# The first four loads of a decoder layer, halved by columns over two DMA queues

## What was changed

Each of the first four loads becomes two of half the columns. The first halves stay on SyncE's queue; the second halves are issued by ScalarE, behind the gain. A row of a half is 2 KB long, where it was 4 KB; the bytes are the same. The waits for these tiles ask for both halves.

```diff
+        def load_first_halves(engine, half):
+
+            cols = slice(half * HALF, (half + 1) * HALF)
+            for unit in range(2):
+                t = TILE_ORDER[unit]
+                first = unit * COLS + half * HALF
+                engine.dma_start(input_rows(t)[:, cols], x[t * P:(t + 1) * P, cols]).then_inc(x_loaded[t], 16)
+                engine.dma_start(w_raw[:, 0, unit, cols], weights[PAIRS[0], :, first:first + HALF])\
+                    .then_inc(first_loaded[unit], 16)
+
...
-            for unit in range(2):
-                load_x(TILE_ORDER[unit])
-                sp.dma_start(w_raw[:, 0, unit, :], weights[PAIRS[0], :, unit * COLS:(unit + 1) * COLS])\
-                    .then_inc(first_loaded[unit], 16)
+            load_first_halves(sp, 0)
             load_pair(1)
...
-                    act.wait_ge(first_loaded[unit], 16)
+                    act.wait_ge(first_loaded[unit], 2 * 16)
...
-                act.wait_ge(x_loaded[t], 16)
+                act.wait_ge(x_loaded[t], 2 * 16 if t > 0 else 16)
...
             act.dma_start(gpre_cols[:, :], g_pre).then_inc(gpre_loaded, 16)
+            load_first_halves(act, 1)
             input_squares(TILE_ORDER[0])
             weights_hi(0)
```

## The computation

```python
h = rmsnorm(x, g_pre)
proj = jnp.einsum('btd,de->bte', h, w_in)
xc, bg, cg, zc, q, k, v, za, ga, gb = jnp.split(proj, SPLIT_IDX, axis=-1)
...
merged = jax.nn.sigmoid(ga) * ya + jax.nn.sigmoid(gb) * yb
y = jnp.einsum('btd,de->bte', merged, w_out)
return x + rmsnorm(y, g_post)
```

## Baseline

| what | value |
|---|---|
| time, median of 3 runs | 302.2 us (301.7 to 302.31) |
| the profiled execution | 302.54 us; span 300.8 us (core 5), 298.7 to 300.8 over the cores |
| busy on core 5 | PE 96%, DVE 76%, ACT 58% |
| core 5, 0 to 8 us | DMA share 0.64, 117 GB/s, PE busy 3.73 us |
| core 5, 8 to 16 us | DMA share 0.97, 329 GB/s, PE busy 6.87 us, clock 0.79 |
| core 5, 24 to 32 us | PE busy 8.00 us |

### Its profile

The page is one execution under the profiler, slowest core; times in us unless marked ns, Lnnn a source line. Parts: engine busy times, 40 slices in busy tenths (PEclk is TensorE's granted clock), DMA queues, the critical chain, the costliest instruction groups (busy, mean ns, idle before and its releaser), DMA issues.

```text
span 300.8 us, 4379 instructions; the slowest of 8 cores (298.7 to 300.8 us)
## 1 busy us (share of the span) xinstructions
PE 289.6 (96%) x1657; PEld 253.0 (84%) x1657; DVE 229.1 (76%) x391; ACT 174.8 (58%) x293; POOL 4.8 (2%) x20
## 2 busy tenths in 40 slices
PE   4899999999999999999999999999999999999992
PEld 2779988879999999999999988888888888888881
DVE  1587747997989598989798989999995548646615
ACT  2568536546486768686666676955975443533420
POOL 1100000000000000000000000000000000000001
PEclk9799999999999999999999999999999999999998
DMA  6997662564545433334444444344468564453003
GB/s 119 303 325 270 252 200 89 163 248 150 223 158 170 139 142 139 143 139 160 147 169 169 167 157 156 142 139 145 161 255 270 169 249 150 143 212 135 0 0 141
DMA packets 8516, 51.22 MB, mean 170 GB/s; under 512 B 1328, under 2 KB 1456, under 8 KB 2864
## 3 DMA queue, kind: packets, MB, share of 16 engines
q1 hardware_dynamic: 8352, 50.95, 49.0%
q10 hardware_dynamic: 144, 0.00, 0.0%
HBM read 49.90 MB, written 1.05 MB: 169 GB/s over the span
## 4 chain that ended last, share of the span: by engine, by line
PE 85%; DVE 7%; DMA 4%; ACT 1%; issue 1%; DVEq 0%; SPq 0%; POOLq 0%; POOL 0%; ACTq 0%
PE ring_ps L348 27%; PE ring_ps L339 22%; PE ring_ps L325 15%; PE side_ps L348 7%; DMA w_raw<-weights 4%; PE ring_ps L425 3%; PE side_ps L457 3%; PE side_ps L482 2%; DVE w_lo L812 2%; PE side_ps L468 2%; DVE att L809 1%; DVE qu L812 1%; DVE kk L812 1%; PE ring_ps L391 1%; PE side_ps L382 1%
## 5 line engine op out<-in xcount | busy, mean ns | idle before, releaser
L606 ACT ACTIVATE w_hi<-w_raw 128x1024 fp32r<-128x1024 f32 x90 | 93.8, 1055 | 63.6 <-PE ring_ps L348 35.1
L812 DVE TENSOR_TENSOR w_lo<-w_raw,w_hi 128x1024 fp32r<-128x1024 f32 x90 | 108.8, 1221 | 19.0 <-ACT w_hi L606 18.3
L339 PE MATMUL ring_ps<-h_both,w_hi 128*128 128x512 f32 x192 | 69.3, 398 | 0.0
L348 PE MATMUL ring_ps<-w_hi,h_both 128*128 128x512 f32 x176 | 55.8, 392 | 0.0
L339 PE MATMUL ring_ps<-h_both,w_lo 128*128 128x256 f32 x192 | 49.8, 280 | 0.0
L325 PE MATMUL ring_ps<-h_both,w_hi 128*128 128x258 f32 x256 | 46.1, 281 | 0.0
L339 PEld LDWEIGHTS ring_ps<-h_both,w_hi 128*128 128x128 f32 x192 | 35.8, 188 | 6.5
L325 PEld LDWEIGHTS ring_ps<-h_both,w_hi 128*128 128x128 f32 x256 | 39.3, 188 | 0.3
L348 PEld LDWEIGHTS ring_ps<-w_hi,h_both 128*128 128x128 f32 x176 | 33.0, 188 | 6.8
L339 PEld LDWEIGHTS ring_ps<-h_both,w_lo 128*128 128x128 f32 x192 | 36.3, 189 | 1.3
L325 PE MATMUL ring_ps<-h_both,w_lo 128*128 128x258 f32 x128 | 36.1, 282 | 0.0
(11 more groups left out here) (122 smaller groups left out, 400.0 us busy)
## 6 DMA issues: line engine op xcount, KB each, us to landing
w_raw<-weights SPq DMA_DIRECT2D x44, 1024.0 KB, 5.1
x_rows<-x SPq DMA_DIRECT2D x2, 512.0 KB, 8.4
w_raw<-weights SPq DMA_DIRECT2D x2, 512.0 KB, 10.5
out<-zc SPq DMA_DIRECT2D x4, 256.0 KB, 2.1
zc<-x SPq DMA_DIRECT2D x1, 512.0 KB, 14.0
prob<-g_post SPq DMA_DIRECT2D x1, 512.0 KB, 7.0
mask<-masks SPq DMA_DIRECT2D x1, 384.0 KB, 9.2
rope<-tables SPq DMA_DIRECT2D x1, 192.0 KB, 6.6
```

The lines of the kernel that those rows point to most:

```text
L339: ins = nc.tensor.matmul(dst, w, moving, start=kt == 0 and n == 0, stop=kt == KT - 1 and n == 1)
L348: ins = nc.tensor.matmul(dst, left[:, kt, cols], w[:, a, :], start=kt == 0 and n == 0, stop=kt == KT - 1 and n == 2)
L606: return nc.scalar.activation(dst, src, ACT.Copy)
L812: return nc.vector.tensor_tensor(dst, a, b, ALU.subtract)
```

## A guess before measuring

The prediction took TensorE to bound almost the whole span, with loads through full DMA engines ordering the lead-in. It summed 302.2 - 0.2 for earlier units + 0.4 for later second halves = 302.4 us, range 301.4 to 304.0.

## On the chip

The edit cost 1.9% of the run time.

The kernel became slower: 308.47 us (median of 307.51, 307.59, 309.35 and 329.99 us) against 301.99 us. The ratio is 1.0191, 95% interval 1.0157 to 1.0225, so about 5.8 us were lost; whether the loss reaches 2% is left open by the interval. In the run of 329.99 us, and in one of 332.11 us in the last experiment, one die ran at a lower clock, and the ratios leave both runs out.

A forecast was written before the change was run, and what follows sets the result against it.

The forecast's parts named there:

- The change can act only on the lead-in: Whole span: almost all is TensorE's, so only the stretch before its matmuls run without gaps can change.
- I expect the four tiles to be complete at about the same time: Lead-in loads: engines full at 329 GB/s, share 0.97, between 8 and 16 us; each half-pair only as early as its later half.
- +0.4 us on the second unit: Second weight unit: second halves issued behind the gain's load, some 0.4 us later than SyncE's, priced at +0.4 us.
- a gain: Lead-in, core 5: capped at about 0.2 us, 0.05 plus 0.16 before the second unit; earlier rows bring nothing.
- The strongest way to slower: Second unit: next pair's 8 KB rows compete with ScalarE's 2 KB rows, 1.3 us later, 303.5 us; chance of slower 0.36.
- the sum: Whole time: 302.2 - 0.2 (earlier units) + 0.4 (later second unit) = 302.4 us.
- end near 5.7 us, before core 5 needs them: ScalarE's start: four issues of 0.4 to 0.86 us each and the 1.28 us table load end near 5.7 us.
- Faster: Early loads, 117 GB/s in the first 8 us, must be held by their one queue and the gain land sooner; chance 0.22.

The follow-up runs named there:

- the last experiment: The change with tiles halved by partitions (two queues, 4 KB rows in place of 2 KB): 305.39 us, 1.0072 times the kernel before.

## Looking back

### Why the prediction was wrong

The main cause of the loss: while both queues had work they moved about equal numbers of packets, here one row each, whatever the bytes of a row and whatever was needed first. The tiles that TensorE waits for were cut into 2 KB rows, and half of each was put on a second queue, where it shared the DMA engines with less urgent loads. The second half of the first rows landed with the first half of unit 0 (8.0 and 7.8 us on core 2), and the last half of unit 1 behind the next pair (17.8 and 15.6 us). From 8 to 12 us core 2 moved 212 packets of SyncE's queue and 211 of ScalarE's, and from 12 to 14 us, against the 8 KB rows of the next weight pair, ScalarE's queue got 0.13 MB of 0.55. With the second queue undone alone (all halves on SyncE) the kernel took 1.0038 times the time before, with the shorter rows undone alone (two queues, rows of 4 KB) 1.0072, and with both 1.0191. The parts add up to 1.1% of the 1.9%; the rest, 0.8% (plus or minus 0.5, the root of the summed squares of the three half intervals), arises only when both are there. That fits short rows which lose against long ones where a second queue has them; but each of these two kernels differs from the change in more than one thing: on one queue the next pair is issued 2 to 5 us later, and with the longer rows the gain lands earlier (2.4 to 3.4 us in place of 3.9 to 5.9).

The Trainium skill states such turns: by "DMA: Bandwidth & Descriptors", section "Queues, rings and completion order", each DMA engine alternates between its queues packet by packet, a packet there being typically some 9 to 17 descriptors. The equal counts here agree with turns; how many rows one turn takes no run here shows. The same page, section "Issuing engines are not separate DMA queues", says that issuing from several engines saves only issue time; the traffic here agrees, at 3.9 MB in the first 16 us before and 3.8 MB after, on the mean of the eight cores. What changed is the order of arrival.

Point by point:

- "The change can act only on the lead-in", in the words of the prediction. Right: from the halo's squares on, all cores of both kernels took 280.0 to 280.6 us.
- "I expect the four tiles to be complete at about the same time", because the engines were full and no byte was removed. This is the step that failed. Full engines fix the sum of the bytes, not which tile is complete when. The first rows were whole at 7.5 to 9.1 us in place of 4.4 to 6.6, and unit 1 was split at 15.6 to 17.8 in place of 11.8 to 14.2.
- "+0.4 us on the second unit" for the later issue of the second halves. Mis-sized: +3.6 us on the slowest core (17.75 against 14.17). Even where unit 1 was not waited for, the late first rows and the lower clock behind them cost 3.9 us (core 0 at the halo: 22.30 against 18.36). The prediction looked at the first rows only for a gain, which the spreading of `g_pre` (done at 9.08 us on core 5) would have stopped; it gave no price to rows that come later, and on seven of eight cores they came more than 2 us later.
- The strongest way to slower was the next pair's 8 KB rows against ScalarE's 2 KB rows, with unit 1 1.3 us later and 303.5 us. Right in kind: when the next pair and the loads behind it were held back, no core waited for unit 1 any more, and the time fell from 1.0191 to 1.0114 times that before. Too small, and given as the less likely case, since it left out the first rows and the clock.
- The clock was in no term of the sum. Behind TensorE's waits for the late tiles the granted clock fell to the 1.2 GHz level on seven of eight cores (on one before), and the work that followed ran at it: from unit 1 to the halo 7.87 us in place of 6.57 on the slowest core. With matmuls on zeros in both waits the time was 1.0147, about 1.3 us under the change's; the intervals (1.0112 to 1.0183, 1.0157 to 1.0225) just overlap. On single cores it is clear: with zeros in both waits the slowest core, at a clock of 1.00, took 6.57 us for this stretch, and with zeros in the first alone the slowest, at 0.50 for most of it, 8.96 us.
- The issues and the table load on ScalarE "end near 5.7 us, before core 5 needs them". Right: 5.17 us on core 2, and the rows came at 8.00.
- Faster was said to need an earlier landing of `g_pre` as well. It did land earlier (spread from 4.94 us, not 7.58, on the slowest cores) and brought nothing, as the rows were then missing. Nor was one queue what held the early loads: with two they moved 145 GB/s in the first 8 us in place of 134, on the mean of the cores, and the tiles came later.

What stays open: why the second half of the first rows, issued 0.43 us behind the first, lands 4.1 us behind it on core 2 with 2 KB rows, but 1.5 us behind it on core 1 with 4 KB rows. That it lands with SyncE's half of unit 0 shows that it shares with it, and before the change the 512 KB of unit 0 also landed 3.7 to 4.8 us behind the first rows; the early traffic is slow in all kernels here (104 to 166 GB/s in the first 8 us with the change, 117 to 147 before), and which share of it belongs to what was not isolated. Nor was it isolated why 2 KB rows on one queue bring unit 0 about 1.3 us later (10.7 against 9.4 us, means over the cores).

### What to carry to other kernels

Where the DMA engines were full, a second queue added no traffic (3.8 MB in 16 us in place of 3.9); it changed the order, and loads that were served one after the other arrived together, at the time of the last. Keep the loads that start the kernel on one queue in the order of need, with the longest rows, and before using a second queue list what will stand in the first beside them: by the turns of the queues here, the longer row got more of the bytes. Price a late start tile twice: once for the wait, and once for the work behind it, which can run at TensorE's lower clock.

### What the runs showed of the hardware

- While both had work, two hardware queues of a core moved about equal numbers of packets whatever their rows: 212 and 211 from 8 to 12 us with 2 KB rows on ScalarE's queue, 61 and 66 from 12 to 14 us against 8 KB rows. From 14 to 18 us, with the last of ScalarE's rows, it was 229 and 54.
- The gain's 4 KB, the first load of ScalarE's queue, landed 0.2 us behind the 256 KB that were the first load of SyncE's, on all eight cores of the change (4.1 and 3.9 us on core 2).
- 256 KB in rows of 2 KB landed behind 1 MB in rows of 8 KB that was issued at the same time, on all eight cores (17.8 against 15.6 us on core 2); in rows of 4 KB it landed ahead of it on all eight.
- The length of a wait alone did not decide the clock. With zeros in the first gap only, core 6 lost it at 15.0 us behind a wait of 1.57 us and had it back at 25 us (8.96 us from unit 1 to the halo); core 2, with waits of 1.42 and 2.46 us in the same places, stayed at 1.00 (6.57 us).
